# State space stage: two products per tile on GpSimd, and the next tile's transposes ahead of the state's first output

## What was changed

The masked steps of each tile (`weighted_steps`) and the product of y with z are now instructions of GpSimd. Each writes and reads the same buffers as before, with two semaphores more (`y_made`, `z_done`), and y has two buffers instead of one. On TensorE the transposes of the next tile (`turn`) stand ahead of `off` for the first chunk instead of behind it.

```diff
--- before.py
+++ after.py
@@ -2016,7 +2016,8 @@
         X = [sb(f"x_dt{u}", [P, SH, SHD]) for u in range(2)]
         XD = [sb(f"x_skip{u}", [P, SH, SHD]) for u in range(2)]
         XE, Bt, CB = sb("x_to_end", [P, SH, SHD]), sb("b_tokens", [P, SG, SN]), sb("cb", [P, SG, CH])
-        S, S_mid, tmp, y = sb("ssd_state", [P, SH, SHD]), sb("ssd_mid", [P, SH, SHD]), sb("ssd_tmp", [P, SH, SHD]), sb("ssd_y", [P, SH, SHD])
+        S, S_mid, tmp = sb("ssd_state", [P, SH, SHD]), sb("ssd_mid", [P, SH, SHD]), sb("ssd_tmp", [P, SH, SHD])
+        ys = [sb(f"ssd_y{u}", [P, SH, SHD]) for u in range(2)]
         psT = ctx.enter_context(nc.psum_tensor("ps_tokens", [P, 2, HALF], F32))
         psS = ctx.enter_context(nc.psum_tensor("ps_small", [P, 4, P], F32))
         psG = ctx.enter_context(nc.psum_tensor("ps_seg", [P, SH, CH], F32))
@@ -2027,6 +2028,7 @@
          upd_ready, mid_ready, state_ready, off0_ready, off_ready, diag_ready, off_read, y_read) = (sem("s_" + n) for n in (
              "masks", "small", "decays", "steps", "seg", "seg_exp", "tokens", "tokens_read", "b_tokens", "x", "M", "update",
              "mid", "state", "off0", "off", "diag", "off_read", "y_read"))
+        y_made, z_done = sem("y_made"), sem("y_times_z")
         z_arrived, v_arrived = [sem(f"z_arrived{u}") for u in range(2)], sem("v_arrived")
         block = ctx.enter_context(nc.Block())
         heads = lambda v: v[:, :, None].to_broadcast([P, SH, SHD])
@@ -2046,6 +2048,26 @@
             for u in range(2):
                 sp.wait_ge(z_arrived[u], 16)
             sp.wait_ge(v_arrived, 16)
+
+        @block.gpsimd
+        def _(pool):
+            def weighted_steps(p):
+                if p >= 2:
+                    pool.wait_ge(seg_ready, p - 1)
+                pool.tensor_tensor(steps[p % 2], own_upto[:, None, :].to_broadcast([P, SH, CH]),
+                                   m.adt[:, p, :, None].to_broadcast([P, SH, CH]), ALU.mult).then_inc(W_ready, 1)
+
+            pool.wait_ge(masks_made, 1)
+            weighted_steps(0)
+            weighted_steps(1)
+            for p in range(TT):
+                if p + 2 < TT:
+                    weighted_steps(p + 2)
+                if p % 4 == 0:
+                    pool.wait_ge(z_arrived[p // 4], 16)
+                pool.wait_ge(y_made, p + 1)
+                z = m.z[:, p, :]
+                pool.tensor_tensor(z, z, ys[p % 2][:, :, :].rearrange("p h n -> p (h n)"), ALU.mult).then_inc(z_done, 1)
 
         @block.scalar
         def _(act):
@@ -2136,9 +2158,9 @@
             seg(1)
             for p in range(TT):
                 update(p)
-                off(p, 0, S, state_ready, off0_ready)
                 if p + 1 < TT:
                     turn(p + 1)
+                off(p, 0, S, state_ready, off0_ready)
                 diag(p)
                 off(p, 1, S_mid, mid_ready, off_ready)
                 if p + 2 < TT:
@@ -2146,12 +2168,6 @@
 
         @block.vector
         def _(dve):
-            def weighted_steps(p):
-                if p >= 2:
-                    dve.wait_ge(seg_ready, p - 1)
-                dve.tensor_tensor(steps[p % 2], own_upto[:, None, :].to_broadcast([P, SH, CH]),
-                                  m.adt[:, p, :, None].to_broadcast([P, SH, CH]), ALU.mult).then_inc(W_ready, 1)
-
             def by_tokens(p):
                 dve.wait_ge(T_ready, p + 1)
                 xs = by_head(psT[:, 0, :])
@@ -2175,8 +2191,6 @@
                 last = dve.tensor_copy(own_after[rows(c), :], m.after[rows(c), rows(c)])
             dve.drain()
             dve.sem_inc(masks_made, 1)
-            weighted_steps(0)
-            weighted_steps(1)
             dve.memset(S[:, :, :], 0.0).then_inc(state_ready, 1)
             by_tokens(0)
             dve.wait_ge(es_made, 1)
@@ -2198,21 +2212,16 @@
                 if p + 1 < TT:
                     to_end(p + 1)
                     within(p + 1)
-                if p + 2 < TT:
-                    weighted_steps(p + 2)
                 dve.wait_ge(off_ready, p + 1)
+                if p >= 2:
+                    dve.wait_ge(z_done, p - 1)
+                y = ys[p % 2]
                 dve.tensor_tensor(y[:, :, :], psZ[:, :, :], es_of(0, p), ALU.mult).then_inc(off_read, 1)
                 dve.drain()
                 dve.wait_ge(diag_ready, p + 1)
                 dve.tensor_tensor(y[:, :, :], psY[:, :, :], y[:, :, :], ALU.add).then_inc(y_read, 1)
                 dve.drain()
-                dve.tensor_tensor(y[:, :, :], y[:, :, :], XD[p % 2][:, :, :], ALU.add)
-                dve.drain()
-                if p % 4 == 0:
-                    dve.wait_ge(z_arrived[p // 4], 16)
-                z = m.z[:, p, :]
-                dve.tensor_tensor(z, z, y[:, :, :].rearrange("p h n -> p (h n)"), ALU.mult)
-                dve.drain()
+                dve.tensor_tensor(y[:, :, :], y[:, :, :], XD[p % 2][:, :, :], ALU.add).then_inc(y_made, 1)
 
 
 def band_attention(nc, m, a):
```

## The program it belongs to

```python
def ssd_scan(xdt, adt, bm, cm):
    ...
    a_cs = jnp.cumsum(A, axis=2)
    seg = a_cs[:, :, :, None] - a_cs[:, :, None]
    causal = jnp.tril(jnp.ones((L, L), dtype=bool))[:, :, None, None]
    decay_ls = jnp.exp(jnp.where(causal, seg, -jnp.inf))
    cb = jnp.einsum('bclgn,bcsgn->bclsg', Cm, Bm)
    y_diag = jnp.einsum('bclsg,bclsge,bcsgep->bclgep', cb, decay_ls, X)
    decay_to_end = jnp.exp(a_cs[:, :, -1:] - a_cs)
    states = jnp.einsum('bclgn,bclge,bclgep->bcgepn', Bm, decay_to_end, X)
    chunk_decay = jnp.exp(a_cs[:, :, -1])

    def step(h, inp):
        st, dec = inp
        return h * dec[..., None, None] + st, h

    _, prev = lax.scan(step, jnp.zeros_like(states[:, 0]),
                       (jnp.moveaxis(states, 1, 0), jnp.moveaxis(chunk_decay, 1, 0)))
    ...
    y_off = jnp.einsum('bclgn,bcgepn,bclge->bclgep', Cm, prev, jnp.exp(a_cs))
    return (y_diag + y_off).reshape(b, s, SSD_HEADS, SSD_HEAD_DIM)
...
    y = ssd_scan(xs * dt[..., None], dt * A, bm, cm)
    y = y + d_skip.astype(jnp.float32)[:, None] * xs
    y = y.reshape(b, s, SSD_WIDTH) * jax.nn.silu(z.astype(jnp.float32))
```

## Baseline

| what | value |
|---|---|
| time, median of 3 runs (lowest, highest) | 2814.64 us (2814.05, 2816.74) |
| the profiled execution: its own time, its span | 2813.97 us, 2812.2 us |
| busy share of the span: PE, PEld, DVE, ACT, POOL | 84%, 59%, 42%, 27%, 4% |
| state space stage, first to last VectorE instruction | 1562.2 us to 1653.2 us from the span's start |
| GpSimd fill (MEMSET) of 128x512 words, and of 128x1024 | 530 ns, 957 ns |

### Profiler output for the unedited kernel

One profiled execution on the slowest core, in us unless ns is written; L12 is line 12 of the kernel. 1 busy time (PEld: TensorE's weight loads), 2 busy tenths in 40 slices (PEclk: granted clock), 3 DMA queues, 4 the chain that ended last, 5 costly groups with the idle time before them and its releaser, 6 DMA issues. The chain is left out here.

```text
span 2812.2 us, 30604 instructions
## 1 busy us (share of the span) xinstructions
PE 2350.4 (84%) x11081; PEld 1650.3 (59%) x11081; DVE 1171.6 (42%) x2161; ACT 752.2 (27%) x1214; POOL 116.6 (4%) x163
## 2 busy tenths in 40 slices
PE   5999866696878778839999778889899896899897
PEld 4688633585323223316888446567688685688685
DVE  3320155554111111135343565445666623677613
ACT  3221223410000000037221125521444311344411
POOL 0000000002111111100000000000000000000000
PEclk9899978796999999969999889988999998899998
DMA  4011201345999999934123200035232323132322
GB/s 157 17 59 52 97 1 46 142 150 215 411 418 415 412 412 403 405 141 161 40 79 130 95 20 20 1 127 172 68 94 92 105 97 135 60 97 90 104 98 83
DMA packets 157346, 416.27 MB, mean 148 GB/s; under 512 B 21319, under 2 KB 66606, under 8 KB 140876
## 3 DMA queue, kind: packets, MB, share of 16 engines
q1 hardware_dynamic: 139980, 371.07, 35.4%
q0 software_dynamic: 17280, 44.07, 4.5%
HBM read 389.61 MB, written 45.38 MB: 155 GB/s over the span
## 5 line engine op out<-in xcount | busy, mean ns | idle before, releaser
L2619 PE MATMUL ps_up<-big_rounded,weight_ring_rounded 128*128 128x512 f32 x2112 | 496.5, 397 | 18.3 <-DVE weight_ring_rounded L2501 18.3
L2619 PEld LDWEIGHTS ps_up<-big_rounded,weight_ring_rounded 128*128 128x128 f32 x2112 | 400.2, 190 | 114.3 <-DVE weight_ring_rounded L2501 9.8
L1411 PE MATMUL ps_hid<-big,gatheredT 128*64 128x512 f32 x1024 | 260.1, 666 | 80.0 <-DMA big<-in_moe_w_dram 78.7
L2742 PE MATMUL ps_down<-weight_ring_rounded,hidden_rounded 128*128 128x512 f32 x1056 | 249.8, 399 | 24.1 <-DVE weight_ring_rounded L2501 24.1
L2501 DVE TENSOR_TENSOR weight_ring_rounded<-weight_ring,weight_ring_rounded 128x1024 fp32r<-128x1024 f32 x132 | 160.5, 1223 | 237.9 <-ACT weight_ring_rounded L2495 236.5
L2742 PEld LDWEIGHTS ps_down<-weight_ring_rounded,hidden_rounded 128*128 128x128 f32 x1056 | 201.0, 191 | 72.9 <-DVE weight_ring_rounded L2501 25.0
L1411 PEld LDWEIGHTS ps_hid<-big,gatheredT 128*64 128x64 f32 x1024 | 89.7, 153 | 249.3 <-issue 247.5
L2495 ACT ACTIVATE weight_ring_rounded<-weight_ring 128x1024 fp32r<-128x1024 f32 x132 | 138.3, 1057 | 236.9 <-DMA weight_ring<-in_w_down_dram 173.7
L360 PE MATMUL ps_mix_in<-big_rounded,weight_ring_rounded 128*128 128x512 f32 x768 | 180.3, 397 | 0.0
L360 PE MATMUL ps_gla_in<-weight_ring_rounded,big_rounded 128*128 128x512 f32 x768 | 178.6, 395 | 0.0
L315 DVE TENSOR_TENSOR weight_ring_rounded<-weight_ring,weight_ring_rounded 128x2048 fp32r<-128x2048 f32 x30 | 68.4, 2290 | 250.7 <-ACT weight_ring_rounded L310 250.5
(11 more groups left out here) (415 smaller groups left out, 2840.2 us busy)
## 6 DMA issues: line engine op xcount, KB each, us to landing
big<-in_moe_w_dram SPq DMA_DIRECT2D x192, 1024.0 KB, 20.3
weight_ring<-in_w_up_dram SPq DMA_DIRECT2D x176, 256.0 KB, 2.9
weight_ring<-in_w_down_dram SPq DMA_DIRECT2D x88, 256.0 KB, 2.8
ada_piece<-in_w_ada_dram POOLq DMA_DIRECT2D x32, 512.0 KB, 4.1
weight_ring<-in_gla_w_in_dram SPq DMA_DIRECT2D x12, 1024.0 KB, 4.9
weight_ring<-in_w_in_dram SPq DMA_DIRECT2D x12, 1024.0 KB, 6.0
big<-in_x_dram SPq DMA_DIRECT2D x16, 512.0 KB, 9.1
contribution_now<-contributions SPq DMA_DIRECT2D x16, 512.0 KB, 4.8
```

Of the source, the lines that this page charges most:

```text
L1411: last = pe.matmul(B.psU[rows_of_half(h), s, :].rearrange("p (w n) -> p w n", w=2), B.xT[s][:, k, rows_of_half(h)], m.w13[u][:, :, k, :], ...
L2619: last = pe.matmul(ps[:, 4 * s + n, :], R(weights[i][:, k, c * P:(c + 1) * P]), R(m.hT[j](2 * q + k)), start=(q == k == i == j == 0), stop ...
L2742: last = pe.matmul(ps[:, t, c, :], u[i][:, k, t * P:(t + 1) * P], R(weights[j][:, c, :]), start=(k == i == j == 0), stop=(k == FT - 1 and ...
```

## Timing with the edit

Faster: a run takes 0.77% less time than it did.

The changed kernel takes 2792.78 us (median of 4 runs, 2789.50 to 2793.41), against 2814.35 us for the one before on the same chip: ratio 0.9923, 95% interval 0.9906 to 0.9940, or 21.6 us less. The profiled execution took 2789.5 us, with a span of 2787.8 us. That lies 24.4 us under the span before, and the state space stage accounts for 20.9 of them. From the first VectorE copy to the first scores matmul of the next stage it lasted 1653.61 - 1562.21 = 91.4 us before and 1628.79 - 1558.31 = 70.5 us after. Another 3.9 us come from the stages ahead, which the change doesn't touch: the stage began 3.9 us sooner (the executions of the kernel before lie up to 7.2 us apart). The stages behind took 0.4 us longer.

What follows compares the result with a forecast made beforehand. The prediction took TensorE's 8.7 us a tile as the bound: 7 periods of 2.6 us, 18.2 us, less about 0.4 us for the last product and 1 us for gaps, gave 17 us, so 2798 us, range 2790 to 2806.

Steps and rivals of the forecast that it cites:

- faster, by about 17 us, within 2790 to 2806 us: Whole kernel: 2798 us predicted, 8 times in 10 within that range; faster by over 0.2% given 0.92.
- TensorE would be the fuller engine at 8.7 us a tile: State space stage's tiles: TensorE's 8.7 us of work sets the period, down 2.6 us from 11.3.
- its other case: Tiles, if denser work raises the clock above 0.78: VectorE's 7.9 us bound the period, gaining 23 us; no chance given.
- moving the transposes would take VectorE's wait away: TensorE's order: transposes ahead of `off` bring the next tile's inputs earlier, ending VectorE's wait of 1.9 us a tile.
- two operations less on VectorE: VectorE in each tile: two operations of 0.69 us removed, leaving 7.5 us, about 7.9 with drains.
- the edges of the stage, 0.4 us: Last product with z: slower on GpSimd, taking about 0.4 us off the gain.
- the 1 us for gaps in the middle tiles: Gaps left in the stage: 1 us subtracted from the gain of seven periods.
- GpSimd has the time: GpSimd in each tile: two-input operations take an estimated 1 to 1.5 us, two of them far under 8.7 us.
- the first `off`, now later, holds nothing up: TensorE's `off` ends later, but VectorE has 2.3 us of other work before it overwrites S.
- The way to slower that the prediction feared: GpSimd's two operations take 2.5 us each and hold VectorE up: 1.7 us a tile more, 2826.5 us; slower given 0.03.

## Looking back

### Why the prediction was right in time and wrong about the bound

**The main cause.** Before, a tile was a loop through both engines. VectorE got the transposes and worked 4.9 us up to the masked steps; only then could TensorE run `seg`, `update`, `off` and the next transposes, 6.0 to 7.1 us. TensorE idled 2.9 us for the masked steps, its granted clock was 0.80 over the middle tiles, and behind the idle time `seg`, `update` and `off` took up to 1.97, 2.08 and 1.97 us, where they take 1.07, 1.13 and 1.03 at a clock of 1.00. One such round of the kernel before, from the transposes' first reader on VectorE to the next, with a clock of 0.50 from `seg` to `off`:

```profile
1582.87 0.69 DVE L2158 TENSOR_TENSOR x_dt<-ps_tokens,dt 128x512 f32<-128x512 f32 x1 [1.41 <-PE ps_small L2097]
...
1587.09 0.68 DVE L2152 TENSOR_TENSOR big<-own_upto,adt 128x512 f32<-128x512 f32 x1
...
1587.83 1.97 PE L2082 MATMUL ps_seg<-big,own_after 64*64 64x512 f32 x4 [2.92 <-DVE big L2152]
...
1589.73 2.08 PE L2107 MATMUL ps_ends<-x_to_end,b_tokens 64*128 64x256 f32 x8
...
1591.73 1.97 PE L2116 MATMUL ps_off<-ssd_state,big 128*64 128x256 f32 x4
...
1594.97 0.69 DVE L2158 TENSOR_TENSOR x_dt<-ps_tokens,dt 128x512 f32<-128x512 f32 x1 [2.43 <-PE ps_small L2097]
```

With the masked steps made ahead on GpSimd the loop is open and the clock is 1.00. VectorE's own work, 7.75 us, is then the whole tile in place of 11.2. Of these 3.5 us the loop and its low clock were 1.9: with nothing moved, and unused matmuls filling TensorE's idle time, a tile took 9.34 us, all of it VectorE's work. The other 1.6 us are the two operations taken off VectorE with their drains (0.60 + 0.77 + 0.16 = 1.53 us by the starts in the timelines).

**Right: faster, by about 17 us, within 2790 to 2806 us.** It measured 2792.78 us, 21.6 us less than the kernel before. The range was wide enough for two different bounds, TensorE's 8.7 us a tile and VectorE's 7.9, so a time within it says nothing for the first, on which the 17 us rested. In the trace the state space stage gave 20.9 us; 3.9 us more fell ahead of it, where nothing was changed.

**Wrong: TensorE would be the fuller engine at 8.7 us a tile.** This step carried TensorE's busy time over from the trace before as if it were a fixed amount of work, but it was measured at a clock of 0.78. In the changed kernel's trace the same instructions fill 6.4 us a tile at a clock of 1.00, VectorE waits for nothing in the middle tiles, and VectorE is the bound. The prediction named this as its other case, with VectorE's 7.9 us as the period and 23 us as the gain. That was the case that came: 7.75 us, and 21.6.

**Wrong in its reason: moving the transposes would take VectorE's wait away.** Moved alone, they cut that wait from 1.9 us a tile to 0.54; in the changed kernel it goes without them. With both products on GpSimd and the transposes in their old place the kernel took 2792.96 us, which the runs do not tell from the changed one, and a middle tile took 7.75 us in both. With the transposes moved alone it took 8.0 us less than the kernel before: the move shortens the same loop that the masked steps open, so it has nothing left to give in the middle tiles once they are gone from it. In the first tile it gave 1.1 us (8.39 us against 9.46).

**Half right: two operations less on VectorE.** They do not count alike. With the product with z alone on GpSimd the kernel gained nothing (ratio 1.0008, 0.9999 to 1.0018), since the product lay beside the loop and its time became wait. With the masked steps alone the ratio was 0.9960 (0.9944 to 0.9976), 9.8 us by the medians and 12.5 us of the stage. Once the loop is open the product counts in full: put back on VectorE, beside masked steps on GpSimd, it cost 6.4 us of the stage in the one run made.

**Sized wrong: the edges of the stage, 0.4 us.** Seven periods gave 23.8 us (from the first `ssd_tmp<-ssd_state` to the last, 79.04 us before and 55.23 after), and the edges took 2.9 back. Of the prediction's terms, the last product is 0.6 us slower on GpSimd and not 0.4, and the 1 us for gaps in the middle tiles was not needed; the rest was in neither. The start is 0.8 us longer, because GpSimd makes the masked steps for the third tile while VectorE wants to run `within`, 1.56 us instead of 0.76. The end is 2.1 us longer. TensorE idles 2.46 us ahead of the last `update`, which then takes 2.08 us at a granted clock of 0.50:

```profile
1617.69 2.08 PE L2129 MATMUL ps_ends<-x_to_end,b_tokens 64*128 64x256 f32 x8 [2.46 <-DVE x_to_end L2180]
...
1624.85 0.69 DVE L2219 TENSOR_TENSOR ssd_y<-ps_off,decays 128x512 f32<-128x512 f32 x1 [1.33 <-PE ps_off L2138]
...
1627.18 1.26 POOL L2070 TENSOR_TENSOR big<-big,ssd_y 128x512 f32<-128x512 f32 x1 [4.98 <-DVE ssd_y L2224]
```

These lines of the changed kernel's timeline show VectorE waiting 1.33 us for a late `off`, and the last product at 1.26 us on GpSimd against 0.69 on VectorE. With the transposes in their old place, which leaves the last tile the same instructions in the same order, TensorE idled 2.44 us at this spot, but the granted clock stayed at 1.00, the last `update` took 1.14 us, VectorE did not wait, and the end took 6.97 us against 8.40 here and 6.31 before. So about 1.4 of the 2.1 us go with the low clock and 0.7 with the last product and GpSimd beside VectorE.

**Right: GpSimd has the time.** The estimate was 1 to 1.5 us for an operation. The masked steps took 1.04 us and the product 1.26 when nothing ran beside it, 1.65 in the other tiles.

**Right: the first `off`, now later, holds nothing up.** VectorE never waited to overwrite S in the middle tiles.

**The way to slower that the prediction feared is real but small here.** GpSimd and VectorE do hold each other up. In the middle tiles of the changed kernel it is GpSimd that waits: the product is issued while VectorE runs `ssd_tmp<-ssd_state`, which reads two operands from SBUF, and takes 1.6 us (1.58 to 1.66) instead of 1.26. Behind it the masked steps fall beside `x_dt` and `x_skip`, which read one operand from PSUM, and delay nothing. With the masked steps alone on GpSimd they start right behind `seg` and fall on `within`, which then took 1.60 us instead of 0.75. In the changed kernel GpSimd starts on them only when it is done with the product, and so falls on a harmless place. The Trainium skill ("SBUF — State Buffer", "Who interferes with whom") says that a VectorE instruction with two SBUF inputs contends with a GpSimd instruction that reads SBUF, and that the order of issue decides which of them is blocked. The traces agree, with 1.60 us against 0.75 for VectorE and 1.65 against 1.26 for GpSimd.

### What to carry to other kernels

- Where two engines wait for each other in every round, look for the loop first. Time taken off an engine beside the loop becomes wait (0 us gained for an operation of 0.69 us), and an operation in the loop can give about three times its length (2.1 us of a tile, from 11.2 to 9.1, for one of 0.69 us).
- TensorE's busy time is no amount of work while its granted clock is low: ask what the same instructions take at full clock before you call it the bound. Here 8.7 us a tile at a clock of 0.78 were 6.4 at 1.00.
- Two changes that each shorten the same loop do not add: moved alone, the transposes gave 8.0 us, and on top of the other change nothing that the runs can show.

### What the hardware showed

- Unused work can pay. Ten matmuls a tile whose result nobody reads made the kernel 0.3% faster (0.9958 to 0.9980), as TensorE no longer idled 2.9 us and its granted clock stayed at 1.00, the 2.4 GHz level; without them it was 0.80 on average, a mix of that level and 1.2 GHz. The Trainium skill ("TensorE: Matmul & The Clock Gate", "What's actually happening") tells of matmul bursts that start slow again after the array has idled, and of 1.2 and 2.4 GHz as the two rates; by that the trace agrees, with 2.08 us for `update` behind idle time and 1.13 without. The length of one idle time does not settle it here: 2.46 us ahead of the last `update` were followed by a clock of 0.50 and 2.08 us for it in the changed kernel, and 2.44 us at the same spot by 1.00 and 1.14 us with the transposes in their old place.
- A GpSimd read beside a VectorE instruction with two SBUF operands delays whichever of the two came second, by up to 0.85 us here. Beside VectorE instructions that read PSUM it delays nothing: `x_dt` and `x_skip` took 0.68 us with GpSimd busy and without.
